# Attention heads of an encoder block on eight cores: how row maxima reach the query rows, and where head outputs are normalised

## The chip, the cores and the metric

The program runs on all eight cores of one Trainium2 chip; each core computes its own 256 of the 2048 output frames. The metric is the device time of the slowest core, in microseconds. A core has TensorE (PE, with a queue of weight loads of its own, PEld), VectorE (DVE), ScalarE (ACT), GpSimd (POOL) and SyncE (SP), which issues all transfers here. Each engine works through its own list in order, and the lists are tied together by semaphores.

## The reference

Sixteen meta frames stand ahead of 2048 frames of width 1024. One layer is computed: normalisation, one input projection, eight heads of forgetting attention (width 64) beside a multi-scale pooling, an output projection, and a gated MLP with a short convolution. The attention is the part that matters here:

```python
q, k, v = z[..., :512], z[..., 512:1024], z[..., 1024:1536]     # 8 heads of 64
F = cumsum(log_sigmoid(f_logit), axis=1)                        # one gate per frame and head
s = einsum('bqhd,bkhd->bhqk', q / 8, k)
p = softmax(where(causal, s + F[t] - F[s], -1e30), axis=-1)
a = einsum('bhqk,bkhd->bqhd', p, v)
h = h + concatenate([a, pooled], axis=-1) @ w_out
```

## The kernel before

A core owns two sets of 128 frames with two more in front of each, QN = 260 query columns in all. Keys stand on partitions in NS = 17 tiles of 128; tiles 1 to 8 see all 260 queries, tiles 9 to 16 only the later 130. Everything is fp32; products that need it are made of rounded high halves and low halves.

A head h runs over the key tiles n = 0 to 16, and PE's order is written out by hand (loop over `HEADS` and `NS` in the tensor block). In each tile PE does, in this order: two score matmuls (L1363, L1364) and, on a diagonal tile, a mask matmul (L1302); the maxima matmuls of the next head that `MAX_HALVES` puts into the first half of the tile (L1322); the turn or the spread, if it is their tile; the weighing of tile n-3 with the values (L1373, fp32, two passes); the maxima matmuls of the second half. The weighing is therefore three tiles late, and its last three tiles fall into the first three tiles of the next head. ACT takes the exponential of each tile (L722) and in the first tiles copies the high halves of the keys of the next head (L714); the first part of the keys of the head after next is copied behind the exponential of tile 16.

The softmax needs the row maximum before the scores. For this a cheaper product of the next head runs along (L1322), and DVE folds its 17 tiles into two running maxima (L945, L948) and these into one (L953). At tile `TURN_AT` PE transposes the 128x260 maxima in three pieces (turn, L1334), so that queries stand on partitions, and DVE reduces each piece to one column of `top` (L958). To bring the 260 maxima back into a row on all partitions, DVE multiplies the identity with them (`diag`, L961 and L965), and at tile `SPREAD_AT` PE multiplies `diag` with a matrix of -1 (spread, L1340). DVE then writes the row, as a rounded high half and a remainder, into two rows of Q2 that the scores of the next head read (shifts, three operations, L972, L973, L975). The scores of the next head wait for this.

Each head's weighed values and their row of sums lie in one of two PSUM banks. ACT copies both out (L734, L735) at the tiles of `COPY_AT`, into one `o_sb` and one `sums` for a pair of heads, so heads 2 and later wait until the pair before was normalised. DVE inverts the sums of a pair in six pieces (L982) in heads 2, 4 and 6, PE spreads them over 128 partitions (L1347) at the tiles of `INV_AT`, and DVE multiplies (L987). The fourth pair follows behind the heads. Turn, spread, and the spread of sums use the same bank, `turn_ps`.

POOL makes the low halves of the keys (L590, one long subtraction per head), and in heads 2 and 4 behind it those of two early weights (L507), whose high halves ACT makes at tiles 8 and 10.

For head 0 the maxima, turn and spread stand between the steps of the last keys' projection (`FIRST_MAX`, `FIRST_TURN`, `FIRST_SPREAD`; L1221).

Of the kernel before, what the change touches and what calls it, by code (L numbers as in the profile page):

```python
# [157 lines left out]
MAX_HALVES = [[x for x in range(NS) if 1 + x * 21 // NS == half] for half in range(2 * NS)]  # L158
TURN_AT, SPREAD_AT = 12, 14
# [7 lines left out]
RECIPS = len(RECIP_AT)  # L167
# [9 lines left out]
FIRST_TURN, FIRST_SPREAD = (3, 2), (3, 6)  # L177
# [40 lines left out]
def encoder_block(nc, i_, out):  # L218
    with ExitStack() as ctx:
# [13 lines left out]
        ones, minus, tri = sb("ones", [P, P]), sb("minus", [P, P]), sb("tri", [P, P])  # L233
# [63 lines left out]
        xT, (prob, o_sb, sums, cat32, dd, run_second, halves), (own_raw, own_sq) = region(  # L297
            2 * KT * RING * 4,
            lambda at: pair("xT", [P, KT, RING], at),
            lambda at: ([sb(f"prob{s}", [P, QN], F32, at) for s in range(PROBS)], sb("o_sb", [P, QN], F32, at),  # L300
                        sb("sums", [P, QN], F32, at),
                        sb("cat32", [P, KT, QN], F32, at), pair("dd", [P, GROUPS, QN], at),
                        [sb(f"run_second{e}", [P, QN], F32, at) for e in range(2)], sb("halves", [P, P], F32, at)),
# [12 lines left out]
        (shift_hi, diag), token_diag = region(  # L316
            2 * QN * 4,
            lambda at: (sb("shift_hi", [P, QN], F32R, at), sb("diag", [P, QN], F32, at)),
            lambda at: sb("token_diag", [P, 2 * P], F32, at))
# [24 lines left out]
        max_done, max_read, turn_done, top_done, diag_done = (sem(n) for n in (  # L344
            "max_done", "max_read", "turn_done", "top_done", "diag_done"))
        spread_done, shift_step, shift_done = sem("spread_done"), sem("shift_step"), sem("shift_done")
# [50 lines left out]
        def head_rows(h):  # L397

            return (slice(0, HD), 64, 96) if h % 2 == 0 else (slice(HD, P), 0, 32)

# [101 lines left out]
        def _(pool):  # L502
# [99 lines left out]
            nc.gpsimd.memset(sums[:, :], 1.0).then_inc(sums_set, 1)  # L602
            nc.gpsimd.memset(halves[:, :], 0.0).then_inc(sums_set, 1)
            pool.wait_ge(sums_set, 2)
            for e in range(2):
                nc.gpsimd.memset(halves[64 + 32 * e:65 + 32 * e, e * HD:(e + 1) * HD], 1.0).then_inc(sums_set, 1)
            pool.wait_ge(sums_set, 4)
# [25 lines left out]
        def _(act):  # L633
# [114 lines left out]
            act.wait_ge(ones_set, 2)  # L748
# [44 lines left out]
            for h in range(HEADS):  # L793
                for n in range(NS):
                    exps(h, n)
                    if h + 1 < HEADS and n < len(CHUNKS) - 1:
                        key_hi(h + 1, n + 1)
                    if h + 2 < HEADS and n == NS - 1:
                        key_hi(h + 2, 0)
                    for done in COPY_AT:  # L800
                        if COPY_AT[done] == (h, n):
                            copy_o(done)
                    if h + 1 in OUT_EARLY and n in (8, 10):
                        split_hi(OUT_EARLY[h + 1][(n - 8) // 2])
                    if h == 1 and n >= 8 and n < 8 + GROUPS:
                        g = n - 8
                        act.wait_ge(d_done, g + 1)
                        nc.scalar.activation(by_set(dd.hi[:, g, :]), by_set(u32[:, g, :], REACH), ACT.Copy).then_inc(dhi_done, 1)
                    if h == HEADS - 1:

                        if n == 2:
                            act.wait_ge(klo_done, HEADS)
                        if 2 <= n < 5:
                            cat_split(n - 2)
                        if n in (6, 8, 10, 12):
                            cat_split(PAIRS + (n - 6) // 2)
# [52 lines left out]
        def _(dve):  # L869
# [85 lines left out]
            def tops(h):  # L955

                dve.wait_ge(turn_done, h + 1)
                nc.vector.tensor_reduce(top[:, 0:3], turn_ps[:, 0:3 * P].rearrange("p (t c) -> p t c", t=3), AX_X,  # L958
                                        ALU.max).then_inc(top_done, 1)
                dve.wait_ge(top_done, h + 1)  # L960
                nc.vector.tensor_tensor(diag[:, 0:2 * P].rearrange("p (t c) -> p t c", t=2),  # L961
                                        ident[:, :].rearrange("p (t c) -> p t c", t=1).to_broadcast([P, 2, P]),
                                        top[:, 0:2].rearrange("p (t c) -> p t c", c=1).to_broadcast([P, 2, P]),
                                        ALU.mult).then_inc(diag_done, 1)
                nc.vector.tensor_scalar(diag[:, 2 * P:QN], ident[:, P - REST:P], top[:, 2:3], None, ALU.mult) \  # L965
                    .then_inc(diag_done, 1)
# [11 lines left out]
            def reciprocals(p, x, n=1):  # L978

                dve.wait_ge(o_copied, 4 * (p + 1))  # L980
                part = slice(x * QN // RECIPS, (x + n) * QN // RECIPS)
                nc.vector.reciprocal(sums[64:P, part], sums[64:P, part]).then_inc(recip_done, n)  # L982
# [18 lines left out]
            nc.vector.memset(minus[:, :], -1.0).then_inc(ones_set, 1)  # L1001
# [19 lines left out]
            dve.wait_ge(consts, 6)  # L1021
            factors(0)
# [75 lines left out]
            for h in range(HEADS):  # L1098
                for n in range(NS):
                    if INV_AT.get(h // 2 - 1) == (h, n):  # L1100
                        normalise(h // 2 - 1)
# [7 lines left out]
                    if h and h % 2 == 0 and n in RECIP_AT:  # L1109
                        reciprocals(h // 2 - 1, RECIP_AT.index(n))  # L1110
                    if h == HEADS - 1:
                        if 3 <= n < 6:
                            cat_lows(n - 3)
# [4 lines left out]
            reciprocals(PAIRS - 1, 0, RECIPS)  # L1118
# [97 lines left out]
        def _(pe):  # L1216
# [88 lines left out]
            def maxima(h, x):  # L1305
# [12 lines left out]
                if x == 0 and h >= 5 and h % 2:  # L1318

                    pe.wait_ge(norm_done, (h - 3) // 2)  # L1320
# [4 lines left out]
            def turn(h):  # L1325
# [3 lines left out]
                else:  # L1329
                    pe.wait_ge(shift_done, 2 * h)  # L1330
                    if h >= 5:
                        pe.wait_ge(norm_done, (h - 3) // 2)
# [4 lines left out]
            def spread(h):  # L1337

                pe.wait_ge(diag_done, 2 * (h + 1))
                nc.tensor.matmul(turn_ps[:, 0:QN], minus[:, :], diag[:, :], start=True, stop=True) \  # L1340
                    .then_inc(spread_done, 1)

            def spread_sums(p):
                pe.wait_ge(recip_done, RECIPS * (p + 1))

                pe.wait_ge(shift_done, 2 * min(HEADS, 2 * p + 5))
                nc.tensor.matmul(turn_ps[:, 0:QN], halves[:, :], sums[:, :], start=True, stop=True) \  # L1347
# [60 lines left out]
            pe.wait_ge(ones_set, 2)  # L1408
# [36 lines left out]
            for h in range(HEADS):  # L1445
                for n in range(NS):
# [8 lines left out]
                    elif n in (4, 6, 8, 10):  # L1455
                        map_pool((n - 4) // 2)
                    if INV_AT.get(h // 2 - 1) == (h, n):
                        spread_sums(h // 2 - 1)
# [148 lines left out]
```

## Time and profile before

| | us |
|---|---|
| median of three runs | 602.36 (601.67 to 602.98) |
| the profiled execution | 603.6 |
| its span, slowest core (core 5) | 601.8 |
| spans of the eight cores | 593.7 to 601.8 |
| PE busy | 551.7 (92%) |
| DVE, ACT, POOL busy | 391.5, 284.7, 122.6 |
| attention heads on core 5 | 249.8 to 369.5 |

The profile comes from one execution. Times in its rows count from the start of the span of core 5. In a timeline the number behind the start is the duration; matmuls overlap, so what one costs PE is read from the start of one to the start of the next. In a list of waits stand the total, the number of waits and the longest. The granted clock is a share of 2.4 GHz: 1.00 is 2.4, 0.50 is 1.2.

### The profile page before, as it was taken

To read this page: it belongs to the slowest core of one execution; us is meant where nothing else is said; L and a number is where in the kernel's file an instruction comes from. 1 tells how busy PE (TensorE), PEld (TensorE's weight loads), DVE (VectorE), ACT (ScalarE), POOL (GpSimd) and SP (SyncE) were. 2 spreads that over 40 slices of the span, in tenths; PEclk is the share of its full clock that TensorE was granted. 3 is DMA by queue.
4 is the path that set the end of the run, shared out by engine and by line. 5 is a ranking of instruction groups with operands and counts; after the bars stand their busy time and mean duration, and the time that the engine had idled before them with its cause. 6 is when DMAs were issued, how large, how long until landed. Compare 5 with 4: busy or idle time off the path is not lost.

```text
span 601.8 us, 10959 instructions; the slowest of 8 cores (593.7 to 601.8 us)
## 1 busy us (share of the span) xinstructions
PE 551.7 (92%) x4318; PEld 532.6 (89%) x4318; DVE 391.5 (65%) x725; ACT 284.7 (47%) x545; POOL 122.6 (20%) x90
## 2 busy tenths in 40 slices
PE   1988899999999899999888899969999999999973
PEld 1988899999999899888777789969999999999972
DVE  3895724334324625766768674777788898889875
ACT  6653343152251564368566667653243434343414
POOL 0432853220220420345425230000000000000002
PEclk9999899999999999999899999969999999999987
DMA  8935202202012001221401153664455665565402
GB/s 234 299 100 162 71 2 71 67 4 71 28 44 89 2 4 40 43 57 37 105 18 22 35 176 80 181 194 118 131 176 176 187 191 183 177 186 186 154 1 70
DMA packets 25411, 62.74 MB, mean 104 GB/s; under 512 B 1808, under 2 KB 13200, under 8 KB 24720
## 3 DMA queue, kind: packets, MB, share of 16 engines
q1 hardware_dynamic: 25360, 62.03, 34.4%
q8 instruction: 35, 0.57, 0.4%
q14 instruction: 16, 0.13, 0.1%
HBM read 56.75 MB, written 1.05 MB: 96 GB/s over the span
## 4 chain that ended last, share of the span: by engine, by line
PE 46%; DVE 27%; issue 8%; ACT 6%; POOL 2%; DVEq 0%; ACTq 0%; POOLq 0%
PE bank L1221 15%; PE bank L1291 14%; DVE cv L1173 7%; PE bank L1373 6%; DVE slot_k_lo L874 5%; DVE slot_v_lo L874 4%; DVE cv L1170 3%; PE bank L1322 2%; PE bank L1363 2%; ACT slot_v_hi L647 2%; PE bank L1364 2%; ACT slot_k_hi L647 2%; POOL x_sq L516 2%; DVE cv L1194 1%; DVE up L1160 1%
## 5 line engine op out<-in xcount | busy, mean ns | idle before, releaser
L1291 PE MATMUL bank<-WV_hi,xT_hi 128*128 128x260 f32 x272 | 79.1, 291 | 3.6 <-POOL WV_lo L507 3.6
L722 ACT ACTIVATE prob<-bank,gate 128x260 f32<-128x260 f32 (+3 forms) x136 | 56.0, 425 | 46.8 <-PE bank L1364 27.1
L1291 PE MATMUL bank<-WV_hi,xT_lo 128*128 128x260 f32 x272 | 77.7, 286 | 0.0
L1291 PE MATMUL bank<-WV_lo,xT_hi 128*128 128x260 f32 x272 | 77.4, 285 | 0.0
L1221 PE MATMUL bank<-xT_hi,WK_hi 128*128 128x256 f32 (+1 forms) x256 | 73.1, 286 | 0.0
L1221 PE MATMUL bank<-xT_lo,WK_hi 128*128 128x256 f32 (+1 forms) x256 | 72.3, 282 | 0.0
L1221 PE MATMUL bank<-xT_hi,WK_lo 128*128 128x256 f32 (+1 forms) x256 | 72.0, 281 | 0.0
L1373 PE MATMUL bank<-prob,V 128*65 128x260 f32 (+3 forms) x272 | 68.9, 337 | 2.2 <-ACT sums L735 2.2
L516 POOL TENSOR_TENSOR x_sq<-x_sq 128x1024 f32<-128x1024 f32 (+5 forms) x24 | 36.3, 1513 | 103.0 <-ACT x_sq L653 101.7
L1291 PEld LDWEIGHTS bank<-WV_hi,xT_hi 128*128 128x128 f32 x272 | 51.9, 191 | 4.0 <-POOL WV_lo L507 3.8
L1221 PE MATMUL bank<-xg_hi,slot_k_hi 128*128 128x260 f32 x176 | 51.5, 293 | 2.4 <-DVE h L1141 2.4
L1291 PEld LDWEIGHTS bank<-WV_lo,xT_hi 128*128 128x128 f32 x272 | 52.0, 191 | 0.2
L1291 PEld LDWEIGHTS bank<-WV_hi,xT_lo 128*128 128x128 f32 x272 | 52.0, 191 | 0.0
L1221 PE MATMUL bank<-xg_lo,slot_k_hi 128*128 128x260 f32 x176 | 51.2, 291 | 0.0
L1221 PE MATMUL bank<-xg_hi,slot_k_lo 128*128 128x260 f32 x176 | 51.1, 291 | 0.0
L590 POOL TENSOR_TENSOR K<-K 64x2064 fp32r<-64x2064 f32 x8 | 36.9, 4613 | 69.3 <-ACT K L714 69.3
L623 POOL TENSOR_TENSOR cat<-cat 128x256 f32<-128x256 f32 x3 | 2.1, 736 | 237.2 <-ACT cat L860 237.2
L933 DVE TENSOR_TENSOR K<-bank,rstd 128x256 f32<-128x256 f32 (+1 forms) x32 | 13.5, 423 | 56.7 <-PE bank L1221 56.6
L874 DVE TENSOR_TENSOR slot_v_lo<-raw_late,slot_v_hi 128x1024 fp32r<-128x1024 f32 x36 | 44.0, 1223 | 9.8 <-ACT slot_v_hi L647 9.8
L1221 PEld LDWEIGHTS bank<-xT_hi,WK_lo 128*128 128x128 f32 x256 | 48.4, 189 | 0.0
L1221 PEld LDWEIGHTS bank<-xT_hi,WK_hi 128*128 128x128 f32 x256 | 48.1, 188 | 0.2
L1221 PEld LDWEIGHTS bank<-xT_lo,WK_hi 128*128 128x128 f32 x256 | 48.2, 188 | 0.0
(209 smaller groups left out, 1714.1 us busy)
## 6 DMA issues: line engine op xcount, KB each, us to landing
raw_late<-in_w_gate SPq DMA_DIRECT2D x21, 512.0 KB, 3.5
raw_late<-in_w_value SPq DMA_DIRECT2D x21, 512.0 KB, 4.9
raw_late<-in_w_down SPq DMA_DIRECT2D x21, 512.0 KB, 3.9
x_raw<-in_xb SPq DMA_DIRECT2D x7, 1024.0 KB, 6.5
K<-K SPq DMA_DIRECT2D x8, 516.0 KB, 4.2
raw_late<-in_w_out SPq DMA_DIRECT2D x5, 512.0 KB, 7.0
raw_first<-in_w_v SPq DMA_DIRECT2D x3, 520.0 KB, 6.4
raw_first<-in_w_q SPq DMA_DIRECT2D x3, 512.0 KB, 11.2
```

The source lines that it names most:

```text
L516: nc.gpsimd.tensor_tensor(x_sq[:, 0:half, 0:n], x_sq[:, 0:half, 0:n], x_sq[:, half:2 * half, 0:n], ALU.add).then_inc(add_done, 1)
L590: nc.gpsimd.tensor_tensor(K1[h % 2][rows, :], K32[rows, h // 2, :], K2[h % 2][rows, :].bitcast(F32), ALU.subtract).then_inc(klo_done, 1)
L647: nc.scalar.activation(w.hi[:, w0:w0 + width(i)], raw[raw_slot(i)][:, 0:width(i)], ACT.Copy) \
L722: nc.scalar.activation(prob[s % PROBS][:, c0:QN], score_ps[s % 3][:, c0:QN], ACT.Exp, scale=SCALE, bias=gate[:, n, h:h + 1]).then_inc(exp_ ...
L874: nc.vector.tensor_tensor(w.lo[:, part], raw[raw_slot(i)][:, 0:width(i)], w.hi[:, part].bitcast(F32), ALU.subtract).then_inc(w_lo_dve, 1)
L933: nc.vector.tensor_tensor(K32[:, m, pos], proj_ps[u % 2][:, 0:n], rstd[:, ring], ALU.mult) \
L1170: nc.vector.tensor_scalar(to, shifted[2], t[2], t[3], ALU.mult, ALU.add).then_inc(tap_done, 1)
L1173: nc.vector.scalar_tensor_tensor(to, shifted[tap], t[tap], to, ALU.mult, ALU.add).then_inc(tap_done if tap else conv_done[w], 1)
L1221: mm = nc.tensor.matmul(dst, w.part(a)[:, w0 + k * P:w0 + (k + 1) * P], moving(b, k), start=first and x == 0 and y == 0, stop=last and x = ...
L1291: mm = nc.tensor.matmul(v_ps[v % 4][:, 0:VH], xT.part(a)[:, k, f0:f0 + P], WV.part(c)[:, w0:w0 + VH], start=k == 0 and y == 0, stop=k == K ...
L1322: mm = nc.tensor.matmul(ps[:, c0:QN], K2[h % 2][:, k0:k0 + P], Q2[:, h, c0:QN], start=True, stop=True)
L1373: nc.tensor.matmul(o_ps[h % 2][0:VD, c0:QN], V32[:, n, h, :], prob[s % PROBS][:, c0:QN], start=n == 0, stop=True, skip_group_check=True).t ...
```

## The change

The maxima are spread without a diagonal: one column of `top`, read with stride zero 128 times, is the stationary operand, and a negative identity, made once by DVE, is the moving one; three matmuls of 128, 128 and 4 columns take the place of one of 260. The shift rows take two operations instead of three. Each head's output is copied straight into `cat32` at tile 4 of the next head, and its sums into a row of their own, so that no copy waits for a normalised pair. The reciprocals of pairs 0 and 1 are taken together (128 partitions) in heads 4 and 5, those of pair 2 in heads 6 and 7, and the first three pairs are spread and normalised in head 7 at tiles 1, 2 and 4; the low and high halves that follow them there start one tile later. Turn and spread are at tiles 11 and 13 instead of 12 and 14, in head 0's case the spread one step sooner, and the 17 maxima are dealt over 20 half tiles instead of 21.

```diff
-MAX_HALVES = [[x for x in range(NS) if 1 + x * 21 // NS == half] for half in range(2 * NS)]
-TURN_AT, SPREAD_AT = 12, 14
+MAX_HALVES = [[x for x in range(NS) if 1 + x * 20 // NS == half] for half in range(2 * NS)]
+TURN_AT, SPREAD_AT = 11, 13
-COPY_AT = {0: (1, 4), 1: (2, 4), 2: (4, 1), 3: (4, 4), 4: (6, 1), 5: (6, 4), 6: (7, 4)}
-INV_AT = {0: (3, NS - 1), 1: (5, NS - 1), 2: (7, 1)}
-RECIP_AT = [6, 8, 10, 13, 15, 16]
+COPY_TILE = 4
+RECIP_AT = [(4, 12), (4, 14), (4, 15), (5, 12), (5, 14), (5, 15), (6, 12), (6, 14), (6, 15), (7, 0), (7, 1), (7, 2)]
+NORM_TILE = {1: 0, 2: 1, 4: 2}
-FIRST_TURN, FIRST_SPREAD = (3, 2), (3, 6)
+FIRST_TURN, FIRST_SPREAD = (3, 2), (3, 5)
...
             def copy_o(h):
-                row = 64 + 32 * (h % 2)
+                row = sum_row(h)                       # h % 4 * 32
                 act.wait_ge(pv_done, NS * (h + 1))
-                if h >= 2:
-                    act.wait_ge(norm_done, h // 2)
-                else:
-                    act.wait_ge(sums_set, 1)
-                nc.scalar.activation(o_sb[rows, :], o_ps[h % 2][0:HD, 0:QN], ACT.Copy).then_inc(o_copied, 1)
-                nc.scalar.activation(sums[row:row + 1, :], o_ps[h % 2][HD:VD, 0:QN], ACT.Copy).then_inc(o_copied, 1)
+                act.wait_ge(sums_set, 1)
+                nc.scalar.activation(cat32[rows, h // 2, :], o_ps[h % 2][0:HD, 0:QN], ACT.Copy).then_inc(o_copied, 1)
+                nc.scalar.activation(sums[row:row + 1, h // 4, :], o_ps[h % 2][HD:VD, 0:QN], ACT.Copy).then_inc(o_copied, 1)
...
             def tops(h):
                 ...
-                dve.wait_ge(top_done, h + 1)
-                nc.vector.tensor_tensor(diag[:, 0:2 * P]..., ident..., top[:, 0:2]..., ALU.mult).then_inc(diag_done, 1)
-                nc.vector.tensor_scalar(diag[:, 2 * P:QN], ident[:, P - REST:P], top[:, 2:3], None, ALU.mult)...
             def shifts(h):
                 dve.wait_ge(spread_done, h + 1)
-                nc.vector.tensor_copy(shift_hi[lo:lo + 1, :], turn_ps[lo:lo + 1, 0:QN]).then_inc(shift_step, 1)
                 nc.vector.tensor_copy(Q2[hi:hi + 1, h, :], turn_ps[hi:hi + 1, 0:QN]).then_inc(shift_done, 1)
-                dve.wait_ge(shift_step, h + 1)
-                nc.vector.tensor_tensor(Q2[lo:lo + 1, h, :], turn_ps[lo:lo + 1, 0:QN],
-                                        shift_hi[lo:lo + 1, :].bitcast(F32), ALU.subtract).then_inc(shift_done, 1)
+                dve.wait_ge(shift_done, 2 * h + 1)
+                nc.vector.tensor_tensor(Q2[lo:lo + 1, h, :], turn_ps[hi:hi + 1, 0:QN],
+                                        Q2[hi:hi + 1, h, :].bitcast(F32), ALU.subtract).then_inc(shift_done, 1)
...
             def spread(h):
-                pe.wait_ge(diag_done, 2 * (h + 1))
-                nc.tensor.matmul(turn_ps[:, 0:QN], minus[:, :], diag[:, :], start=True, stop=True).then_inc(spread_done, 1)
+                pe.wait_ge(top_done, h + 1)
+                for x, (c0, first) in enumerate(((0, 0), (P, 0), (2 * P, P - REST))):
+                    mm = nc.tensor.matmul(turn_ps[:, c0:c0 + P - first], top[:, x:x + 1].to_broadcast([P, P]),
+                                          minus_ident[:, first:P], start=x == 0, stop=True, skip_group_check=True)
+                mm.then_inc(spread_done, 1)
             def spread_sums(p):
-                pe.wait_ge(recip_done, RECIPS * (p + 1))
-                pe.wait_ge(shift_done, 2 * min(HEADS, 2 * p + 5))
-                nc.tensor.matmul(turn_ps[:, 0:QN], halves[:, :], sums[:, :], start=True, stop=True)...
+                pe.wait_ge(recip_done, (RECIPS, RECIPS, 2 * RECIPS, 2 * RECIPS + 1)[p])
+                pe.wait_ge(sums_set, 6)
+                if p == 0:
+                    pe.wait_ge(shift_done, 2 * HEADS)
+                else:
+                    pe.wait_ge(norm_done, p)
+                rows = slice(64 * (p % 2), 64 * (p % 2) + 64)
+                nc.tensor.matmul(turn_ps[:, 0:QN], halves[rows, p % 2, :], sums[rows, p // 2, :], start=True, stop=True)...
...
             def normalise(p):
-                nc.vector.tensor_tensor(cat32[:, p, :], o_sb[:, :], turn_ps[:, 0:QN], ALU.mult).then_inc(norm_done, 1)
+                nc.vector.tensor_tensor(cat32[:, p, :], cat32[:, p, :], turn_ps[:, 0:QN], ALU.mult).then_inc(norm_done, 1)
...
+            nc.vector.tensor_scalar(minus_ident[:, :], ident[:, :], -1.0, None, ALU.mult).then_inc(ones_set, 1)
             factors(0)
...
             # maxima and turn of the later heads: no wait for a normalised pair any more
-                    if h >= 5:
-                        pe.wait_ge(norm_done, (h - 3) // 2)
```

On POOL `sums` and `halves` are filled for two pairs instead of one, with four rows of ones instead of two.

## Rows read from the trace of the kernel before

**Rows 1.** Waits of PE's weight loads, 240 to 376 us: total, count, longest.

```profile
PEld bank L1340 <- DVE diag L965: 6.0, 7, 1.6
...
PEld bank L1363 <- DVE Q L975: 3.0, 5, 1.3
...
PEld bank L1373 <- issue: 2.8, 3, 1.3
```

**Rows 2.** Timeline of PE, end of head 1: start, duration, instruction, [idle before].

```profile
272.43 0.33 PE L1322 MATMUL bank<-Q,K 128*128 128x260 f32 x1
...
273.21 0.60 PE L1373 MATMUL bank<-prob,V 128*65 128x258 f32 x2
...
273.81 0.54 PE L1334 MATMUL bank<-ident,run_first 128*128 128x128 f32 x3
...
274.19 0.39 PE L1373 MATMUL bank<-prob,V 128*65 128x130 f32 x2
...
274.58 0.38 PE L1373 MATMUL bank<-prob,V 128*65 128x130 f32 x2
...
275.60 0.70 PE L1340 MATMUL bank<-diag,minus 128*128 128x260 f32 x2 [0.46 <-DVE diag L965]
...
276.14 0.39 PE L1373 MATMUL bank<-prob,V 128*65 128x130 f32 x2
...
277.05 0.27 PE L1302 MATMUL bank<-ident_r,mask_r 128*128 128x128 f32 x1
...
278.44 0.39 PE L1322 MATMUL bank<-Q,K 128*128 128x260 f32 x1
```

**Rows 3.** Timeline of DVE, end of head 1.

```profile
273.32 0.43 DVE L953 TENSOR_TENSOR run_first<-run_first 128x260 f32<-128x260 f32 x1
...
274.39 0.56 DVE L958 TENSOR_REDUCE fe<-bank 128x3 f32<-128x384 f32 x1 [0.64 <-PE bank L1334]
...
276.35 0.43 DVE L972 CAST shift_hi<-bank 1x260 fp32r<-1x260 f32 x1 [0.80 <-PE bank L1340]
```

**Rows 4.** Timeline of ACT, end of head 1.

```profile
277.75 0.64 ACT L714 ACTIVATE K<-K 64x528 fp32r<-64x528 f32 x1
```

**Rows 5.** Timeline of PE, from head 6 into head 7.

```profile
356.32 0.28 PE L1302 MATMUL bank<-ident_r,mask_r 128*128 128x128 f32 x1
...
357.00 0.39 PE L1363 MATMUL bank<-Q,K 128*128 128x260 f32 x1 [0.18 <-DVE Q L975]
```

**Rows 6.** Timeline of PE, from head 3 into head 4.

```profile
307.85 0.28 PE L1302 MATMUL bank<-ident_r,mask_r 128*128 128x128 f32 x1
...
309.94 0.36 PE L1322 MATMUL bank<-Q,K 128*128 128x260 f32 x1
```

**Rows 7.** Timeline of DVE, head 4.

```profile
320.26 1.75 DVE L953 TENSOR_TENSOR run_second<-run_second 128x260 f32<-128x260 f32 x1
```

**Rows 8.** Timeline of POOL, head 4.

```profile
319.35 4.87 POOL L507 TENSOR_TENSOR slot_k_lo<-raw,slot_k_hi 128x1024 fp32r<-128x1024 f32 x2 [0.46 <-ACT slot_k_hi L647]
```

**Rows 9.** Timeline of PE, heads 2 and 4: turn and last mask.

```profile
288.30 0.55 PE L1334 MATMUL bank<-ident,run_second 128*128 128x128 f32 x3
...
293.68 0.41 PE L1302 MATMUL bank<-ident_r,mask_r 128*128 128x128 f32 x1
...
322.06 0.55 PE L1334 MATMUL bank<-ident,run_second 128*128 128x128 f32 x3 [1.15 <-DVE run_second L953]
...
326.13 0.27 PE L1302 MATMUL bank<-ident_r,mask_r 128*128 128x128 f32 x1
```

**Rows 10.** Windows of core 5: busy by engine, granted clock, DMA.

```profile
277.00:294.00 17.00, 15.24 (x103) 13.23 (x102) 13.35 (x32) 11.50 (x26) 8.24 (x3) 0.92 0.36 94
...
292.00:293.00 1.00, 1.00 (x7) 1.00 (x6) 0.78 (x2) 0.00 (x0) 0.00 (x0) 0.50 0.77 287
...
309.00:327.00 18.00, 14.27 (x103) 12.22 (x102) 13.77 (x30) 12.38 (x28) 9.53 (x3) 1.00 0.14 31
```

**Rows 11.** Window of core 6, head 4.

```profile
309.00:327.00 18.00, 15.14 (x91) 13.49 (x92) 12.75 (x27) 11.53 (x26) 9.54 (x3) 0.82 0.14 30
```

More of the change, by code:

```diff
@@ L232, in encoder_block @@
         ident_r, mask_r = sb("ident_r", [P, P], F32R), sb("mask_r", [P, P], F32R)
-        ones, minus, tri = sb("ones", [P, P]), sb("minus", [P, P]), sb("tri", [P, P])
+        ones, minus_ident, tri = sb("ones", [P, P]), sb("minus_ident", [P, P]), sb("tri", [P, P])
         rstd = sb("rstd", [P, RING])
@@ L295, in encoder_block @@
         raw = raw + raw_first + raw_late
-        xT, (prob, o_sb, sums, cat32, dd, run_second, halves), (own_raw, own_sq) = region(
+        xT, (prob, sums, cat32, dd, run_second, halves), (own_raw, own_sq) = region(
             2 * KT * RING * 4,
             lambda at: pair("xT", [P, KT, RING], at),
-            lambda at: ([sb(f"prob{s}", [P, QN], F32, at) for s in range(PROBS)], sb("o_sb", [P, QN], F32, at),
-                        sb("sums", [P, QN], F32, at),
+            lambda at: ([sb(f"prob{s}", [P, QN], F32, at) for s in range(PROBS)],
+                        sb("sums", [P, 2, QN], F32, at),
                         sb("cat32", [P, KT, QN], F32, at), pair("dd", [P, GROUPS, QN], at),
-                        [sb(f"run_second{e}", [P, QN], F32, at) for e in range(2)], sb("halves", [P, P], F32, at)),
+                        [sb(f"run_second{e}", [P, QN], F32, at) for e in range(2)], sb("halves", [P, 2, P], F32, at)),
             lambda at: (sb("own_raw", [P, KT, UN], F32, at), sb("own_sq", [P, KT, UN], F32, at)))
@@ L343, in encoder_block @@
         run_done = sem("run_done")
[L344 to L346 removed]
+        max_done, max_read, turn_done, top_done = (sem(n) for n in (
+            "max_done", "max_read", "turn_done", "top_done"))
+        spread_done, shift_done = sem("spread_done"), sem("shift_done")
         score_done, exp_done, pv_done, o_copied = (sem(n) for n in ("score_done", "exp_done", "pv_done", "o_copied"))
@@ L601, in _ @@
             pool.wait_ge(proj_out, PROJ_UNITS)
[L602 to L607, printed above, removed]
+            nc.gpsimd.memset(sums[:, :, :], 1.0).then_inc(sums_set, 1)
+            nc.gpsimd.memset(halves[:, :, :], 0.0).then_inc(sums_set, 1)
+            for odd in range(2):
+                pool.wait_ge(sums_set, 2 + 2 * odd)
+                for e in range(2):
+                    row = sum_row(2 * odd + e)
+                    nc.gpsimd.memset(halves[row:row + 1, odd, e * HD:(e + 1) * HD], 1.0).then_inc(sums_set, 1)
+            pool.wait_ge(sums_set, 6)
             key_lo(1)
@@ L727, in copy_o @@
                 rows = head_rows(h)[0]
-                row = 64 + 32 * (h % 2)
+                row = sum_row(h)
                 act.wait_ge(pv_done, NS * (h + 1))
-                if h >= 2:
-                    act.wait_ge(norm_done, h // 2)
-                else:
-                    act.wait_ge(sums_set, 1)
-                nc.scalar.activation(o_sb[rows, :], o_ps[h % 2][0:HD, 0:QN], ACT.Copy).then_inc(o_copied, 1)
-                nc.scalar.activation(sums[row:row + 1, :], o_ps[h % 2][HD:VD, 0:QN], ACT.Copy).then_inc(o_copied, 1)
+                act.wait_ge(sums_set, 1)
+                nc.scalar.activation(cat32[rows, h // 2, :], o_ps[h % 2][0:HD, 0:QN], ACT.Copy).then_inc(o_copied, 1)
+                nc.scalar.activation(sums[row:row + 1, h // 4, :], o_ps[h % 2][HD:VD, 0:QN], ACT.Copy) \
+                    .then_inc(o_copied, 1)
             def cat_split(k):
@@ L799, in _ @@
                         key_hi(h + 2, 0)
-                    for done in COPY_AT:
-                        if COPY_AT[done] == (h, n):
-                            copy_o(done)
+                    if h and n == COPY_TILE:
+                        copy_o(h - 1)
                     if h + 1 in OUT_EARLY and n in (8, 10):
@@ L1108, in _ @@
                             shifts(h + 1)
-                    if h and h % 2 == 0 and n in RECIP_AT:
-                        reciprocals(h // 2 - 1, RECIP_AT.index(n))
+                    if (h, n) in RECIP_AT:
+                        reciprocals(RECIP_AT.index((h, n)))
                     if h == HEADS - 1:
-                        if 3 <= n < 6:
-                            cat_lows(n - 3)
+                        if n in NORM_TILE:
+                            normalise(NORM_TILE[n])
+                        if 4 <= n < 7:
+                            cat_lows(n - 4)
                         if n in (5, 7, 9, 11):
@@ L1337, in spread @@
             def spread(h):
-                pe.wait_ge(diag_done, 2 * (h + 1))
-                nc.tensor.matmul(turn_ps[:, 0:QN], minus[:, :], diag[:, :], start=True, stop=True) \
-                    .then_inc(spread_done, 1)
-            def spread_sums(p):
-                pe.wait_ge(recip_done, RECIPS * (p + 1))
-                pe.wait_ge(shift_done, 2 * min(HEADS, 2 * p + 5))
-                nc.tensor.matmul(turn_ps[:, 0:QN], halves[:, :], sums[:, :], start=True, stop=True) \
+                pe.wait_ge(top_done, h + 1)
+                if h == 0:
+                    pe.wait_ge(ones_set, 2)
+                for x, (c0, first) in enumerate(((0, 0), (P, 0), (2 * P, P - REST))):
+                    mm = nc.tensor.matmul(turn_ps[:, c0:c0 + P - first], top[:, x:x + 1].to_broadcast([P, P]),
+                                          minus_ident[:, first:P], start=x == 0, stop=True, skip_group_check=True)
+                mm.then_inc(spread_done, 1)
+            def spread_sums(p):
+                pe.wait_ge(recip_done, (RECIPS, RECIPS, 2 * RECIPS, 2 * RECIPS + 1)[p])
+                pe.wait_ge(sums_set, 6)
+                if p == 0:
+                    pe.wait_ge(shift_done, 2 * HEADS)
+                else:
+                    pe.wait_ge(norm_done, p)
+                rows = slice(64 * (p % 2), 64 * (p % 2) + 64)
+                nc.tensor.matmul(turn_ps[:, 0:QN], halves[rows, p % 2, :], sums[rows, p // 2, :], start=True, stop=True) \
                     .then_inc(sums_spread, 1)
@@ L1454, in _ @@
                             spread(h + 1)
[L1455 to L1458, printed above, removed]
+                    else:
+                        if n in NORM_TILE:
+                            spread_sums(NORM_TILE[n])
+                        if n in (4, 6, 8, 10):
+                            map_pool((n - 4) // 2)
                     if n >= SLAG:
```

46 lines of the change are left out of this document (20 added, 26 removed).

## The prediction

> **What bounds the kernel now.** I read the page first: PE is busy 92% of the span, so what counts is where PE stands still. The change touches only the attention heads (249.8 to 369.5 us) and the few microseconds ahead of them, so the second view was the waits of PE's weight loads in that stretch [rows 1], which show the stalls at the moment of issue. PE waits 6.0 us for the scaled identities ahead of the spread (7 waits), 3.0 for the shift rows (5) and 2.8 for copies of finished heads (3). The question is therefore not what the removed operations cost on DVE, but which of these stalls go and what is late next. For that I followed one head without extras, head 1, along four marks on PE [rows 2]: last maximum matmul (272.43), turn (273.81), mask of the last tile (277.05), first maximum matmul of the next head (278.44).
>
> From last maximum to turn it takes 1.38 us, and DVE sets it: its last fold starts at 273.32, takes 0.43, and the turn follows 0.06 behind its end [rows 3]. PE arrives in the same moment, so that wait is invisible in the list.
> From turn to mask it takes 3.24 us; in it lie the wait for the diagonal, about 0.60 (tile 14, begun at 274.58, passes like tile 13 in 0.39, so PE is free at 274.97, and the spread starts at 275.60), and the spread, 0.54 [rows 2].
> From mask to next first maximum it takes 1.39 us. The wait for the shift lies there, but it isn't what ends last: ACT copies the keys of the head after next behind the last exponential, from 277.75 for 0.64 [rows 4], and the maximum starts 0.05 behind that copy.
>
> **The change part by part.** *The turn a tile sooner.* By the new formula the last maximum comes half a tile sooner, ahead of tile 10's scores instead of behind them: 0.23 us, as two score matmuls of 130 columns pass in that (273.21 to 273.81 holds one 258-column weighing and two such scores). But the turn still needs 1.38 us behind it. PE now has only tile 10's scores, one weighing and tile 11's scores there, about 1.01, so a new wait of some 0.37 appears in every head; behind it in PE's order stand all scores of tiles 12 to 16, and ACT's exponentials wait for those. The turn itself comes 0.23 sooner.
> *From turn to mask.* The two scaled-identity operations go, so the spread waits for the reduction alone (from 274.39, about 0.56 [rows 3]): ready 1.2 after the turn. PE reaches it at 0.38 for the turn, 0.60 for weighing 8 with scores 12, 0.39 for weighing 9 with scores 13 [rows 2]: 1.37. No wait is left. The path becomes 3.24 - 0.60 (wait) - 0.54 (old spread) + 0.60 (one tile more behind the turn) + S, S being the new spread.
> *S.* Three fp32 matmuls of 128, 128 and 4 columns become six passes with six weight loads, of a stationary operand with stride zero, which no row shows. From below: loads and matmuls passing at the rate of the turn, 0.38 for three [rows 2], less a little: 0.66. From above: six loads of 0.19, the length of a load in the trace, none hidden: 1.14. I take 0.70, near the turn, whose pieces are of the same 128 columns. The path is then 3.40, 0.16 longer, against the turn's 0.23: a head without extras gains 0.07.
> *Two shift operations.* One cast of 0.43 goes [rows 3], and the spread has one more tile behind it. The shift is ready 1.9 behind the spread's start, PE comes to the next head's scores 2.2 behind it: that wait goes. Yet the first maximum still waits for ACT's key copy, 1.39 behind the mask, so up to 0.7 us of waiting moves from the scores to the maximum and nothing is won in heads 0, 1, 2 and 4. Into head 7, which has no maxima, it is won: mask 356.32 to scores 357.00 is 0.68, and becomes 0.25, what a mask and a weighing take to pass: 0.43 [rows 5].
> *Head 0's start.* The longest of the shift waits, 1.3, stands there [rows 1]. One cast less (0.43) and a spread one projection step sooner (three matmuls, estimated 0.36 from the 0.13 that one of the turn takes), less 0.2 for the longer spread: 0.6 won.
> *Pairs normalised in head 7.* Heads 3 and 5 lose a sum spread at their end: mask to next first maximum falls from 2.09 (307.85 to 309.94 [rows 6]) to the 1.39 of the key copy: 0.70 each. Two sum spreads, of the old spread's form and so about 0.5 each [rows 2], go into head 7, where PE has no gap, and the second waits for the first pair's product, about 0.25: 1.2 lost. DVE's product runs beside PE.
> *Copies one head later.* ACT no longer holds a copy for a normalised pair, so the two waits of 1.28 at the third tile of heads 4 and 6 [rows 1] go. In head 6 all of it counts, 1.2; in head 4 about 1.1, see below. Heads 3 and 5 get a copy at tile 4, where heads 1 and 2 already hide one.
> *Reciprocals* go from 18 short ones to 12 and stand behind the reduction and the shift; they are hidden in DVE's wait for PE. POOL's extra fills and DVE's negative identity (128x128, about 0.3) come where both engines have waits; uncovered they would cost under 1 us together.
> *Heads 2 and 4* are where POOL writes the low halves of early weights. In head 4 the last fold took 1.75 instead of 0.43, while POOL's subtractions ran from 319.35 to 324.22 [rows 7, 8]: it ended with the first of them, not after its own time. In head 2 the diagonal met the next one. Turn to mask was 5.38 in head 2 (288.30 to 293.68) and 4.07 in head 4 (322.06 to 326.13) [rows 9]. With the diagonal gone both become 3.40: 2.0 and 0.7. But the fold still meets POOL, so the 0.23 of the earlier turn is not won there; POOL's own operation starts some 1.1 sooner in head 4, as ACT's key copies are no longer held up by a copy, and this is the 1.1 above. PE then waits 2.0 us at one place, head 4's turn, longer than any wait of now.
> The Trainium skill, SBUF — State Buffer (Who interferes with whom), has it that a VectorE operation with two SBUF inputs and a reading GpSimd operation exclude one another for a whole instruction; by that rule the earlier fold buys nothing in these two heads, as the row of head 4 also has it, and if it were only stretched by a fixed time the sum would be better by about 0.5.
> *The clock.* In head 2 PE stood 1.6 us, and the granted clock was 0.50 behind it, 1.2 GHz, in 292 to 293; over the head 0.92; in head 4 it kept 1.00 [rows 10]. In core 6 it is head 4 that shows 0.82 [rows 11]. What a fall costs: 5.38 against head 4's 4.07, which kept its clock, is 1.3, of which 0.1 is the longer wait: 1.2. It is already inside the 2.0. I expect the fall to come back in head 4 behind the 2.0 us wait: +1.2.
>
> **The sum.** 0.6 (start) + 5 x 0.07 (heads 0, 1, 3, 5, 6) + 2.0 + 0.7 + 2 x 0.7 + 1.1 + 1.2 + 0.4 = 7.8 won; 1.2 lost in head 7 and 1.2 to the clock: 5.4 us net. Everything behind the heads hangs on their end and moves with it. The profiled execution took 603.6 (span 601.8), 1.2 above the median of the runs, 602.36; from its own time it gives 598.2, from the median, against which I forecast, **597.0**.
>
> **The rivals.** (a) No fall of the clock in head 4: 595.8. For it: this core kept 1.00 there through three waits [rows 10]. Against: none of those was 2.0.
> (b) The key copy doesn't hold the first maximum, and the waits simply vanish: 0.7 more in six heads, 592.8. Against: the 0.05 between copy and matmul.
> (c) DVE falls behind in the denser maxima, five in five half tiles, and its last fold is one operation late, 0.4 in seven heads: 599.8. For: no slack at the turn. Against: DVE waits for PE in that stretch.
> (d) Slower: the six loads of the spread aren't hidden and each stands in front of its own pass, 0.19 and about 0.28: S is 2.8, 2.1 more in eight spreads, 613.8. It decides from S = 1.4 on. Against: loads and matmuls of the turn pass in 0.13 a pair. The Trainium skill, TensorE: Matmul & The Clock Gate (Part 3), says that loads run beside matmuls in flight only where their row groups differ; all six use every row, and by that alone it would come out so. The trace does not agree: full-height scores pass with their loads beneath.
> (e) The change doesn't do what it says: the gap at the turn takes all back, because the fold is later than PE by more than I count, or the next stage waits for something that doesn't move: 602.
>
> **How the numbers follow.** Forecast 0.47, (a) 0.25, (b) 0.08, (c) 0.10, (d) 0.05, (e) 0.05. S at 1.14 would add 3.5 and carries the range up to 600.6; a fixed stretch and no fall of the clock carry it down, to 593.8 with a third of (b). A measurement of this kernel can tell about 0.2% (1.2 us) from no change. Faster 0.89, same 0.06, slower 0.05.
>
> **What would show it.** Right: a wait of about 0.4 us at the turn in heads without extras, 2 us in head 4; none at the spread, none at the scores of a head's first tile, about 0.7 at its first maximum behind ACT's key copy; no wait at the third tile of heads 4 and 6; a spread of about 0.7; head 7 1.2 longer behind its first scores. Wrong: spread passes with gaps, fold ends that drift away from the last maximum by more than 1.4, or a clock below 1.00 in more heads than one.

## The result, and the profile after

The changed kernel takes 597.97 us (median of 20 runs) against 602.19 for the kernel before on the same chips: a ratio of 0.9936, 95% interval 0.9921 to 0.9952, so 2.9 to 4.8 us won. The forecast was 597.0, with 593.8 to 600.6 as its range. Three of the 20 runs, in which some cores ran at a lower clock and the kernel took 611 to 623 us, are left out of the ratio. The profiled execution took 599.54 us, with a span of 597.8 on core 6.

The page of the changed kernel, parts 1 and 2:

```profile
span 597.8 us, 10994 instructions; the slowest of 8 cores (591.7 to 597.8 us)
...
PE 550.2 (92%) x4350; PEld 532.0 (89%) x4350; DVE 379.2 (63%) x695; ACT 284.7 (48%) x545; POOL 123.1 (21%) x92
...
PEclk9999899999999999999998999989999999999978
```

PE's share has not moved; DVE has 30 instructions fewer. As before, the answer lies in the waits of PE's weight loads between 240 and 376 us (core 6; total, count, longest), which answer to [rows 1]:

```profile
PEld bank L1320 <- ACT K L718: 4.0, 7, 0.7
PEld bank L1330 <- DVE run_second L954: 3.7, 4, 2.0
PEld bank L1330 <- DVE run_first L954: 1.3, 3, 0.5
...
PEld bank L1378 <- ACT prob L726: 0.7, 2, 0.3
PEld bank L1368 <- DVE Q L968: 0.4, 1, 0.4
```

The list has changed hands. The wait ahead of the spread (6.0 in [rows 1]) is gone, of the shift's 3.0 only 0.4 is left, at head 0's start, and the waits for copies are gone. In their place stand the turn (L1330), 5.0 behind DVE's last fold in seven heads, and the first maximum of a head (L1320), 4.0 behind ACT's key copy. Both were forecast. In the kernel before the same two places had 1.6 and 0.8 (core 5):

```profile
PEld bank L1334 <- DVE run_second L953: 1.6, 2, 1.3
...
PEld bank L1322 <- ACT K L714: 0.8, 3, 0.4
```

PE's timeline on core 6, which answers to [rows 2, 5, 9]: the end of head 1 (last maximum L1320, turn L1330, spread L1339, mask L1303, next first maximum); turn and spread of head 4; the step from head 6 into head 7; the first spread of sums (L1352) in head 7 and the last in the output stage:

```profile
271.99 0.47 PE L1320 MATMUL bank<-Q,K 128*128 128x260 f32 x1
...
273.55 0.55 PE L1330 MATMUL bank<-ident,run_first 128*128 128x128 f32 x3 [0.31 <-DVE run_first L954]
...
274.94 0.78 PE L1339 MATMUL bank<-minus_ident,fe 128*128 128x128 f32 x6
275.57 0.42 PE L1378 MATMUL bank<-prob,V 128*65 128x130 f32 x2
...
276.90 0.27 PE L1303 MATMUL bank<-ident_r,mask_r 128*128 128x128 f32 x1
...
278.29 0.39 PE L1320 MATMUL bank<-Q,K 128*128 128x260 f32 x1 [0.44 <-ACT K L718]
...
317.86 0.55 PE L1330 MATMUL bank<-ident,run_second 128*128 128x128 f32 x3 [1.89 <-DVE run_second L954]
...
319.25 1.26 PE L1339 MATMUL bank<-minus_ident,fe 128*128 128x128 f32 x6
320.36 0.67 PE L1378 MATMUL bank<-prob,V 128*65 128x130 f32 x2
...
322.84 0.27 PE L1303 MATMUL bank<-ident_r,mask_r 128*128 128x128 f32 x1
...
350.93 0.28 PE L1303 MATMUL bank<-ident_r,mask_r 128*128 128x128 f32 x1
...
351.18 0.37 PE L1368 MATMUL bank<-Q,K 128*128 128x260 f32 x1
...
352.06 0.70 PE L1352 MATMUL bank<-sums,halves 64*128 64x260 f32 x2
352.69 0.44 PE L1378 MATMUL bank<-prob,V 128*65 128x130 f32 x2
...
370.86 0.70 PE L1352 MATMUL bank<-sums,halves 64*128 64x260 f32 x2
371.50 0.39 PE L1222 MATMUL bank<-cat_hi,slot_k_hi 128*128 128x260 f32 x1
```

In head 1 the new spread takes 0.63 (274.94 to 275.57), the turn comes 1.56 behind the last maximum (1.38 before) with a wait of 0.31 in it, turn to mask is 3.35, mask to next maximum 1.39 as before. In head 4 PE stands 1.89 at the turn, and the same six passes of the spread then take 1.11, as the granted clock has fallen (windows below).

To see where the time went I took the starts of the turns (each line from the turn in one head to the turn in the next; "head 1" below is the line that ends in head 1) from PE's timeline of core 5 in both kernels; on that core the clock falls once in either, in head 2 before and in head 4 after:

| stretch of PE | before | after | |
|---|---|---|---|
| turn of head 0's maxima to first scores | 3.89 | 3.10 | -0.79 |
| first scores to the turn in head 0 | 10.01 | 9.69 | -0.32 |
| head 1: turn in head 0 to turn in head 1 | 14.03 | 14.01 | -0.02 |
| head 2 | 14.49 | 14.57 | +0.08 |
| head 3 | 16.32 | 13.97 | -2.35 |
| head 4 | 17.44 | 15.75 | -1.69 |
| head 5 | 14.89 | 15.59 | +0.70 |
| head 6 | 16.14 | 14.10 | -2.04 |
| turn in head 6 to first output projection | 16.44 | 18.07 | +1.63 |
| output projection, to the next stage's first matmul | 26.23 | 26.61 | +0.38 |
| sum | 149.88 | 145.46 | -4.42 |

Of head 3's 2.35, 1.3 is the clock: on the three cores that kept theirs in head 2 this line took 15.0 before.

### The profile page after: what moved, and what is told of

It reads as the page before. It is cut to its first block, busy times and chain, and to the rows that moved or that the text cites. A ratio compares the mean times of both kernels' runs of the same rounds, so it can differ in the third digit from the quotient of the medians.

```text
span 597.8 us, 10994 instructions; the slowest of 8 cores (591.7 to 597.8 us)
## 1 busy us (share of the span) xinstructions
PE 550.2 (92%) x4350; PEld 532.0 (89%) x4350; DVE 379.2 (63%) x695; ACT 284.7 (48%) x545; POOL 123.1 (21%) x92
## 4 chain that ended last, share of the span: by engine, by line
PE 48%; DVE 25%; issue 7%; ACT 7%; POOL 2%; DVEq 0%; ACTq 0%; POOLq 0%
PE bank L1292 15%; PE bank L1222 14%; PE bank L1378 7%; DVE cv L1174 7%; DVE slot_k_lo L875 5%; DVE slot_v_lo L875 4%; DVE cv L1171 3%; PE bank L1320 3%; PE bank L1369 2%; PE bank L1368 2%; ACT slot_v_hi L651 2%; ACT slot_k_hi L651 2%; POOL x_sq L518 2%; DVE cv L1195 1%; DVE up L1161 1%
```

## The experiments

The theory from here on: PE runs the same instructions between a head's first maximum and the next, whichever stands first, so only its waits count. By that the tile sooner can't win anything unless it takes something out of a wait; and the key copy, POOL's subtraction and the 64 rows of the sum spreads each hold PE at a place of its own, so that each can be taken away by itself. The rival is the prediction's own pricing of the parts.

**The spread and the shift alone**, on the kernel before: the edits of `tops`, `shifts`, `spread` and `minus_ident`, and nothing else of the diff.

> The kernel before with one part of the change alone: the spread from a column of stride zero, and the shift in two operations. Turn and spread stay behind tiles 12 and 14, pairs are normalised where they were. Theory (the tile sooner costs a head what the spread wins): from the turn the spread can start 1.2 behind it, as PE reaches it at 1.16, and lasts 0.63, so turn to mask falls from 3.24 to 2.75 in a head without extras, and the head from 14.03 to about 13.55; with heads 2 and 4, where the diagonal met POOL, 1.5 and 0.8 more, and 0.4 at head 0's start, the kernel takes 596, less than with the whole change (598.0). Rival (the tile sooner is what makes room for the reduction, as my sum had it, a plain head winning 0.07): the spread waits here for the reduction, the heads keep 14.0, and only heads 2 and 4 win: 599.5.

Measured: 595.04 us, ratio 0.988 (0.9863 to 0.9896): 3 us less than with the whole change. PE's timeline, end of head 1, core 7:

```profile
269.68 0.33 PE L1314 MATMUL bank<-Q,K 128*128 128x260 f32 x1
...
271.06 0.54 PE L1326 MATMUL bank<-ident,run_first 128*128 128x128 f32 x3
...
272.25 0.83 PE L1335 MATMUL bank<-minus_ident,fe 128*128 128x128 f32 x6
...
273.88 0.28 PE L1294 MATMUL bank<-ident_r,mask_r 128*128 128x128 f32 x1
...
275.27 0.39 PE L1314 MATMUL bank<-Q,K 128*128 128x260 f32 x1 [0.44 <-ACT K L714]
```

In a plain head no wait is left at the turn or the spread; the spread starts 1.19 behind the turn, turn to mask is 2.82, and head 1 takes 13.61 (14.03 before, 14.01 with the whole change). So a plain head wins 0.42 by this part, and loses 0.40 again by another. The wait of 1.42 at head 2's spread is gone too, and the granted clock is 1.00 behind it on all eight cores, where it had fallen on five.

**The turn a tile later again**, all else changed:

```diff
-MAX_HALVES = [[x for x in range(NS) if 1 + x * 20 // NS == half] for half in range(2 * NS)]
-TURN_AT, SPREAD_AT = 11, 13
+MAX_HALVES = [[x for x in range(NS) if 1 + x * 21 // NS == half] for half in range(2 * NS)]
+TURN_AT, SPREAD_AT = 12, 14
```

> The changed kernel with the turn behind tile 12 again, the spread behind tile 14, and the maxima in their old places; all else as changed. Theory (the tile sooner costs): from last maximum to mask 1.38 + 1.2 + 0.63 + 0.91 = 4.12 in place of 4.87, less the 0.23 by which the maxima came sooner: 0.5 won in each of seven heads, 594.5; the wait at head 4's turn falls from 1.9 to about 1.2, and if the clock then doesn't fall there, 593. Rival (the tile sooner is worth its 0.23 a head, or more): 599.5 or slower.

Measured: 592.72 us, ratio 0.9842 (0.9829 to 0.9856). PE's timeline of core 7, head 1 and the turn of head 4:

```profile
270.83 0.33 PE L1320 MATMUL bank<-Q,K 128*128 128x260 f32 x1
...
272.21 0.54 PE L1330 MATMUL bank<-ident,run_first 128*128 128x128 f32 x3
...
275.03 0.27 PE L1303 MATMUL bank<-ident_r,mask_r 128*128 128x128 f32 x1
...
315.14 0.55 PE L1330 MATMUL bank<-ident,run_second 128*128 128x128 f32 x3 [1.32 <-DVE run_second L954]
```

Last maximum to mask is 4.20, the wait at the turn is gone in a plain head, 1.32 is left in head 4, and behind it the granted clock stays 1.00 on all eight cores. The tile sooner cost 5 us: more than the whole change won. On four cores 1.6 of it is the clock's fall in head 4, which comes with the longer wait there.

**The turn another tile sooner** (`19 // NS`, turn behind tile 10, spread behind tile 12).

> The changed kernel with the turn one tile sooner still: turn behind tile 10, spread behind tile 12, the maxima crowded accordingly. Theory (behind the last maximum DVE needs 1.5 in any case, and each tile taken out of that stretch becomes a wait of PE): last maximum to turn stays 1.52 or a little more, the wait in it grows from 0.27 to about 0.65, each of seven heads is 0.4 longer, 600.8. Rival (a sooner turn is worth its 0.23, and 5.3 between turns at 11 and 12 has another cause): 596.5.

Measured: 600.66 us, ratio 0.998 (0.9963 to 0.9998). Waits of PE's loads, 240 to 370 us, core 5:

```profile
PEld bank L1330 <- DVE run_second L954: 5.2, 4, 2.6
...
PEld bank L1330 <- DVE run_first L954: 1.7, 3, 0.6
```

The time is as expected, the way to it only in part. At a plain head's turn PE stands 0.43, not 0.65, and the head takes 14.25, 0.24 longer, not 0.4. The rest lies in heads 2 and 4, which are 0.65 longer each up to the turn; in head 4 PE stands 2.45, and the clock falls there on all eight cores.

**The pairs alone**, on the kernel before: copies, reciprocals, sum spreads and products as in the change, the rest as it was.

> The kernel before with the other part of the change alone: pairs normalised in the last head, copies a head later, reciprocals in twelve parts; scaled identities, three shift operations and the places of turn and spread as before. Theory (head 7 costs what the changed kernel shows, 1.95, and the output stage 0.4): the two waits for copies won, 1.1 and 1.2, the ends of heads 3 and 5, 0.7 each, in all 3.7 less 2.35: 1.4 won, 600.5. Rival (my terms as they stood: head 7 costs 1.2, the output stage nothing): 2.5 won, 599.4. The lengths of the heads tell the two apart even where the times don't.

Measured: 601.03 us, ratio 0.9981 (0.9966 to 0.9996), 1.1 us won (0.2 to 2.0): nearer the lower figure, which the interval alone doesn't set apart from the rival's. The lengths do: on cores whose clock falls nowhere in the heads (2 and 7 before, 1 and 2 here) the heads fall from 118.45 to 116.67, and the output stage grows from 26.24 to 26.63, 1.4 in all; head 7 is 1.9 longer here too, from its first scores on. On the median core the heads fall from 119.68 to 118.04. With the 7.1 of the spread and the shift the parts alone make 8.2; the change without the tile sooner won 9.4, the whole change 4.

**Sums spread from all 128 rows**, all else changed:

```diff
-                rows = slice(64 * (p % 2), 64 * (p % 2) + 64)
-                nc.tensor.matmul(turn_ps[:, 0:QN], halves[rows, p % 2, :], sums[rows, p // 2, :], start=True, stop=True)...
+                nc.tensor.matmul(turn_ps[:, 0:QN], halves[:, p % 2, :], sums[:, p // 2, :], start=True, stop=True)...
...
+                if h >= 6:
+                    act.wait_ge(sums_spread, 3)
```

> The changed kernel with the four spreads of sums over all 128 rows, the rows of the other pair multiplied by zeros, in place of 64 rows. ACT's copies of heads 6 and 7 wait for the third spread, which is over by then. Theory (loads and matmuls of 64 rows don't pass beneath those of 128 rows: the trace of the changed kernel has PE's loads idle 0.34 behind each such spread): the spread in the output stage costs 0.44 in place of 0.83, those in head 7 about 0.45 in place of 0.62 with a wait of 0.1 ahead; 1.0 to 1.2 won in all, 596.9. Rival (head 7 is 0.75 longer than I counted because its spreads wait for reciprocals and products): 598.0, with the same waits.

Measured: 596.0 us, ratio 0.9899 (0.9882 to 0.9916): 2 us less than the changed kernel, where 1.1 was expected and PE's timeline shows 1.1 (0.72 in head 7, 0.39 in the output stage); the intervals, some 1 us to either side, leave room for the difference. PE's loads around the last spread, in the changed kernel (core 6):

```profile
370.53 0.19 PEld L1222 LDWEIGHTS bank<-cat_hi,slot_k_lo 128*128 128x128 f32 x1
370.86 0.29 PEld L1352 LDWEIGHTS bank<-sums,halves 64*128 64x128 f32 x2
371.49 0.19 PEld L1222 LDWEIGHTS bank<-cat_hi,slot_k_hi 128*128 128x128 f32 x1 [0.34 <-issue]
```

and with 128 rows (core 3):

```profile
366.61 0.19 PEld L1224 LDWEIGHTS bank<-cat_hi,slot_k_lo 128*128 128x128 f32 x1
366.73 0.31 PEld L1353 LDWEIGHTS bank<-sums,halves 128*128 128x128 f32 x2
367.07 0.19 PEld L1224 LDWEIGHTS bank<-cat_hi,slot_k_hi 128*128 128x128 f32 x1
```

From the load ahead of the spread to the load behind it takes 0.96 with 64 rows and 0.46 with 128. With 64 rows the loads stand 0.14 ahead of the spread and 0.34 behind it, with 128 rows they follow one another; what holds them is not shown. The output stage is 26.22 again, and the spreads in head 7 take 0.44 to 0.51.

**POOL's low halves behind the last fold**, all else changed:

```diff
                 if h in OUT_EARLY:
+                    pool.wait_ge(run_done, h + 1)
                     for i in OUT_EARLY[h]:
                         split_lo(i)
```

> The changed kernel with POOL's low halves of the early weights, in heads 2 and 4, held back until the last fold of the maxima of that head is done. Theory (the fold waits for POOL's subtraction, and the wait lets the clock fall): last maximum to turn falls from 3.14 to 1.52 in head 4 and from 2.0 to 1.52 in head 2, no core's clock falls in head 4 (1.6 more on the cores where it does now): 594.5, 596 if the clock falls for another reason. Rival 1 (POOL's subtraction then meets the reduction or the shift, and PE waits at the spread or at the first scores instead): 597 to 598. Rival 2 (the fold is late for another reason): 598.0.

Measured: 595.02 us, ratio 0.9872 (0.9856 to 0.9888). DVE in head 4, the changed kernel (core 6):

```profile
315.75 2.05 DVE L954 TENSOR_TENSOR run_second<-run_second 128x260 f32<-128x260 f32 x1
```

POOL of the same kernel and stretch:

```profile
315.17 4.85 POOL L509 TENSOR_TENSOR slot_k_lo<-raw,slot_k_hi 128x1024 fp32r<-128x1024 f32 x2
```

DVE with POOL held back (core 2, which ran at full clock in the heads):

```profile
310.37 0.43 DVE L955 TENSOR_TENSOR run_second<-run_second 128x260 f32<-128x260 f32 x1
311.44 0.56 DVE L960 TENSOR_REDUCE fe<-bank 128x3 f32<-128x384 f32 x1 [0.64 <-PE bank L1331]
311.91 0.41 DVE L977 RECIPROCAL sums<-sums 128x43 f32<-128x43 f32 x1
...
313.50 0.42 DVE L969 TENSOR_TENSOR Q<-bank,Q 1x260 fp32r<-1x260 f32 x1
```

and POOL there:

```profile
310.93 4.69 POOL L509 TENSOR_TENSOR slot_k_lo<-raw,slot_k_hi 128x1024 fp32r<-128x1024 f32 x2 [1.24 <-DVE run_second L955]
```

The fold takes 0.43 instead of 2.05, the wait at the turn is 0.27 as in a plain head, no core's clock falls there, and the heads take 112.0 to 112.2 on every core (114.1 to 115.9 in the changed kernel). POOL now runs beside the reduction, a reciprocal and the shift, and none of them is longer for it: rival 1 falls.

**The key copy sooner**, all else changed:

```diff
-                    act.wait_ge(score_done, NS * (h - 1))
+                    act.wait_ge(score_done, NS * (h - 2) + CHUNKS[0][1])
...
-                    if h + 2 < HEADS and n == NS - 1:
+                    if h + 2 < HEADS and n == 6:
```

> The changed kernel with one copy of ACT moved: the first chunk of the keys of the head after next is copied behind the exponential of tile 6 of a head, where it has room, in place of behind its last exponential. Theory (this copy holds the first maximum of every head, 1.26 to 1.40 behind the mask, and the shift is ready before it): the seven waits of PE for that copy, 4.0 in all, go; mask to next first maximum falls to about 0.8; the kernel takes 594.0. Rival (the shift row or DVE's fold is late next, by nearly as much: the wait moves from the copy to another): 597 or more.

Measured: 595.12 us, ratio 0.9894 (0.9876 to 0.9912). Waits of PE's loads up to 375 us, core 3:

```profile
PEld bank L1330 <- DVE run_second L954: 3.9, 4, 2.1
...
PEld bank L1320 <- ACT K L718: 0.4, 1, 0.4
```

Six of the seven waits for the copy are gone (0.4 is left, at head 0), and mask to next first maximum is 0.70 to 0.73. So the copy did hold the first maximum, and nothing comes late next. A good 1 us less is won than expected: PE now reaches head 4's turn sooner, stands 2.00 there, and the clock falls on all eight cores, not on four. Against cores that fell in both kernels the heads are 3.5 shorter (115.8 to 112.3).

**All four edits together.**

> The changed kernel with all four edits at once: the turn behind tile 12 and the spread behind tile 14, the spreads of sums over 128 rows, POOL's low halves behind the last fold, the key copy behind tile 6. Theory (each of them takes away a wait of its own; the wait at head 4's turn is shared by two of them, and the clock's fall is counted once): 598.0 - 5.3 (turn) - 2.0 (rows) - 1.5 (what is left of heads 2 and 4) - 4.0 (key copy) = 585.2. Rival (with the heads this dense the shift row, ready 1.75 behind the start of the spread, or DVE's folds set the end of a head: the key copy's part is not won): 589.

Measured: 585.64 us, ratio 0.9746 (0.9724 to 0.9768). The longest waits of PE's loads that are left up to 375 us, core 2:

```profile
PEld bank L1370 <- DVE Q L971: 0.4, 1, 0.4
PEld bank L1323 <- ACT K L719: 0.4, 1, 0.4
```

Both stand at head 0's start. Head 1 takes 13.04, all eight cores need 105.1 to 105.2 for the heads, and the granted clock is 1.00 there on all of them. This kernel beats the one before by 15 us and the changed one by 11 to 12, near the 585.2 expected.

## Why the prediction came out as it did

The direction, the size and the new waits came out; several terms did not, and one gain was credited to the wrong part. On core 5, 4.42 was won where the sum had 5.4; that misses of both signs cancelled in part is luck.

- **The turn a tile sooner.** The step that books "The turn itself comes 0.23 sooner" as a gain, netted to 0.07 a plain head, failed though its total was close (0.02 in head 1). The total is two parts of opposite sign: 0.42 won by the spread, 0.40 lost by the tile sooner. The prediction's own terms had it, 0.60 more behind the turn against 0.23 less in front. I moved a tile's work from in front of the turn to behind it, saw the wait of 0.37 this makes (0.26 to 0.32 on PE, 0.4 at its loads), and never priced the change without that edit. That costing would have shown a spread 1.2 behind the turn with no wait at all. It is the largest lesson of the case: 5 us.
- **S** was 0.63, against 0.70; turn to mask 3.35 against 3.40. Six loads of 0.19 make 1.14, so those of a stationary operand with stride zero pass beneath the matmuls too, and rival (d), slower from S = 1.4 on, is out. The Trainium skill, TensorE: Matmul & The Clock Gate (Part 3), has loads overlapping with matmuls in flight only where row groups differ; the six passes of 0.63 with six loads of 0.19, all over the same rows, don't agree with it.
- **The shift and the key copy.** As predicted: no shift wait behind head 0's start, the first maximum still 1.26 to 1.40 behind the mask, held by the copy; rival (b) is out, by the run with the copy sooner. Into head 7 mask to scores fell to 0.25, as counted.
- **From last maximum to turn** it takes 1.52, not 1.38, so a sign of being wrong did show: the fold ends 1.46 to 1.50 behind the last maximum. It isn't rival (c), as DVE has no operation to catch up with but stands waiting for the last maximum:

```profile
272.50 0.49 DVE L949 SCALAR_TENSOR_TENSOR run_first<-bank,gate,run_first 128x260 f32<-128x260 f32 x1 [0.20 <-PE bank L1320]
```

With the new places this matmul stands directly behind a weighing and passes in 0.47 (271.99 above), where it stood behind scores and took 0.33 (272.43 in [rows 2]): the 0.14. It also starts 0.32 sooner in its head, not 0.23. In the run with the turn another tile sooner it stands behind scores again, and 0.33 and 1.38 are back.
- **Heads 3 and 5** ended 0.69 sooner each (0.70 counted); head 0's start won 0.79, not 0.6; the copy wait and POOL together 1.0 in head 4 (1.1), the copy 1.35 in head 6 (1.2).
- **Head 7** failed in size. From its first scores to the output stage it is 1.95 longer, not 1.2, and the output stage is 0.38 longer, which the sum had at nothing. I took 0.5 for a sum spread from the old spread's 128-row form; the new ones have 64 rows and take 0.60 to 0.63, with 0.1 to 0.2 of wait ahead. The run with 128 rows shows that the height is the cause: there head 7 is 1.22 longer than before, as counted, and the output stage as long as before.
- **Head 4.** The wait of 2.0 stood where it was predicted (1.89), for the reason given: without POOL beside it the fold takes 0.43. The Trainium skill, SBUF — State Buffer (Who interferes with whom), has a VectorE instruction with two SBUF inputs and a GpSimd instruction that reads SBUF contend for a port pair that only one can hold. These rows agree: the fold ended at 317.80, 0.28 behind the end of POOL's first subtraction.
- **The clock** fell there on four of eight cores, among them the slowest, core 6, so forecast and rival (a) each hold on half the chip. A fall there cost 1.62 (turn to mask 4.97 against 3.35), not the 1.2 taken over from head 2, so this term was too small. In windows of the changed kernel the granted clock is 0.83 on core 6, and 1.00 on core 7, which stood as long (1.88):

```profile
core 6: us, PE busy (x) PEld busy (x) DVE busy (x) ACT busy (x) POOL busy (x), PEclk, DMA share, GB/s
314.00:324.00 10.00, 7.91 (x53) 7.19 (x51) 5.68 (x10) 5.08 (x12) 5.94 (x3) 0.83 0.01 3
...
core 7: us, PE busy (x) PEld busy (x) DVE busy (x) ACT busy (x) POOL busy (x), PEclk, DMA share, GB/s
314.00:324.00 10.00, 8.23 (x67) 7.66 (x68) 7.02 (x15) 6.92 (x18) 4.82 (x3) 1.00 0.06 14
```

Head 7 (0.75), the output stage (0.38) and the dearer fall (0.42) make 1.55 less than counted. The start gives back 0.19, and the rest of the heads 0.4: the spread is 0.05 shorter in each of seven, and smaller differences of either sign, the turn among them, nearly cancel. That leaves 4.4, as measured.

## What to carry to other kernels

On an engine that is busy all the time, moving work from one side of a wait to the other wins only what it takes out of waits: list what the engine does between two fixed marks, and count only the waits in it. Price every part of a change with the others absent, as a sum near zero can hide a large gain and a large loss. When a wait goes, look at what is late next and take that as the next edit: here the key copy, POOL's subtraction and the 64 rows, each taken alone, were worth 2 to 4 us (the rows 1.1 by PE's timeline), and with the turn put back they came to 11 to 12.

## What the runs showed of the hardware that I had not expected

- A matmul over 64 rows amid matmuls over 128 costs more than its own passes: 0.96 from the load ahead to the load behind, against 0.46 with all 128 rows, half of them multiplied by zeros. A load itself takes the same for either (0.18 and 0.19).
- The longer PE stood at head 4's turn, the more cores lost their clock: none of eight behind 1.13 to 1.15 and 1.29 to 1.32, four and five behind 1.87 to 1.90, all eight behind 2.00 and 2.45. With a second wait of 1.30 at the spread, one fell in the kernel before (1.13 to 1.15 at the turn) and four with the pairs alone (1.27 to 1.32). The length of a wait isn't all: before, PE stood 1.4 at head 2's spread on every core, and five fell; with the pairs alone two did. Nor is the price fixed: a fall made the line behind it 1.1 to 2.4 longer in the kernel before, 1.6 in the changed one. Why equal waits part the cores stays open.
- POOL's subtraction holds up the fold, with both inputs in SBUF (0.43 to 2.05), and none of the three other forms seen beside it. A reduction out of PSUM took 0.56, a reciprocal 0.41 and a subtraction with one input in PSUM 0.42, all as without it.
